# A wide job for one expert of a top-2-of-8 mixture, computed in plain fp32 beside the split matmuls

**Trace summary.** One profiled execution on the slowest core, in us unless ns is written; L12 is line 12 of the kernel. 1 busy time (PEld: TensorE's weight loads), 2 busy tenths in 40 slices (PEclk: granted clock), 3 DMA queues, 4 the chain that ended last, 5 costly groups with the idle time before them and its releaser, 6 DMA issues.

```text
span 1994.1 us, 26704 instructions
## 1 busy us (share of the span) xinstructions
PE 1923.5 (96%) x9678; PEld 1571.9 (79%) x9678; DVE 1437.8 (72%) x1298; ACT 1127.6 (57%) x941; POOL 45.8 (2%) x46
## 2 busy tenths in 40 slices
PE   4999999999999999989999999999999999999996
PEld 2678777787888897778888888888888888888885
DVE  4454744445455546678898998989889898998995
ACT  3231433444433445467676776767677677676773
POOL 0000120000000003000000000000000000000000
PEclk8999999999999999999999999999999999999998
DMA  9643598767753353559999999999999999999992
GB/s 325 227 172 106 190 316 296 250 232 256 271 190 127 129 205 80 179 201 393 333 383 344 365 362 333 384 344 362 362 341 376 339 369 361 338 378 342 372 355 83
DMA packets 290984, 566.98 MB, mean 284 GB/s; under 512 B 33378, under 2 KB 79136, under 8 KB 290912
## 3 DMA queue, kind: packets, MB, share of 16 engines
q1 hardware_dynamic: 289696, 561.95, 79.0%
q0 software_dynamic: 1216, 4.02, 0.5%
HBM read 560.87 MB, written 5.04 MB: 284 GB/s over the span
## 4 chain that ended last, share of the span: by engine, by line
PE 91%; DVE 3%; issue 1%; ACT 1%; SPq 1%; DMA 1%; DVEq 1%; POOL 0%; ACTq 0%
PE pg L1471 19%; PE pg L1473 18%; PE pg L1472 18%; PE py L1471 9%; PE py L1473 9%; PE py L1472 9%; PE turn_mix L1459 2%; PE py L1780 2%; PE turn_mix L1800 1%; PE turn_mix L1466 1%; DVE lo_gu L871 1%; SPq L407 1%; DMA raw_gu<-in_w_mod_dram 1%; PE turn_mix L1525 1%; DVE scr L906 1%
## 5 line engine op out<-in xcount | busy, mean ns | idle before, releaser
L871 DVE TENSOR_TENSOR lo_gu<-raw_gu,hi_gu 128x2048 fp32r<-128x2048 f32 x330 | 743.4, 2288 | 226.9 <-ACT hi_gu L537 224.7
L537 ACT ACTIVATE hi_gu<-raw_gu 128x2048 fp32r<-128x2048 f32 x330 | 615.9, 1909 | 158.3 <-DMA raw_gu<-in_w_ff_up_dram 73.3
L1471 PE MATMUL pg<-hi_gu,a_hi 128*128 128x512 f32 x1368 | 543.6, 397 | 7.2 <-DVE a_lo L921 2.9
L1473 PE MATMUL pg<-lo_gu,a_hi 128*128 128x512 f32 x1368 | 534.2, 390 | 0.0
L1472 PE MATMUL pg<-hi_gu,a_lo 128*128 128x512 f32 x1368 | 533.0, 390 | 0.0
L879 DVE TENSOR_TENSOR lo_d<-raw_d,hi_d 128x2048 fp32r<-128x2048 f32 x148 | 339.2, 2292 | 55.3 <-ACT hi_d L552 55.3
L552 ACT ACTIVATE hi_d<-raw_d 128x2048 fp32r<-128x2048 f32 x148 | 282.6, 1910 | 151.3 <-PE py L1473 151.3
L1471 PEld LDWEIGHTS pg<-hi_gu,a_hi 128*128 128x128 f32 x1368 | 257.0, 188 | 70.5 <-issue 17.5
L1473 PEld LDWEIGHTS pg<-lo_gu,a_hi 128*128 128x128 f32 x1368 | 256.7, 188 | 55.3
L1472 PEld LDWEIGHTS pg<-hi_gu,a_lo 128*128 128x128 f32 x1368 | 257.3, 188 | 50.5
L1471 PE MATMUL py<-hi_d,hT 128*128 128x512 f32 x680 | 267.4, 393 | 5.0 <-DVE lo_d L879 5.0
(11 more groups left out here) (274 smaller groups left out, 1674.1 us busy)
## 6 DMA issues: line engine op xcount, KB each, us to landing
raw_gu<-in_we_gate_dram SPq DMA_DIRECT2D x252, 512.0 KB, 5.7
raw_gu<-in_we_up_dram SPq DMA_DIRECT2D x252, 512.0 KB, 6.4
raw_d<-in_we_down_dram SPq DMA_DIRECT2D x126, 1024.0 KB, 7.4
raw_gu<-in_w_mod_dram SPq DMA_DIRECT2D x96, 512.0 KB, 5.8
raw_gu<-in_w_ff_gate_dram SPq DMA_DIRECT2D x44, 512.0 KB, 7.7
raw_gu<-in_w_ff_up_dram SPq DMA_DIRECT2D x44, 512.0 KB, 8.6
raw_d<-in_w_ff_down_dram SPq DMA_DIRECT2D x22, 1024.0 KB, 10.4
raw_gu<-in_w_qkv_dram SPq DMA_DIRECT2D x40, 512.0 KB, 4.9
```

The source lines that it names most:

```text
L537: act.activation(dst[:, 4 * h:4 * h + 4, :], raw_gu[:, u.raw_slot, 4 * h:4 * h + 4, :], ACT.Copy).then_inc(gu_hi, 1)
L871: dve.tensor_tensor(lo_[:, k, :], raw_gu[:, u.raw_slot, k, :], hi_[:, k, :].bitcast(F32), ALU.subtract).then_inc(gu_lo, 1)
L1471: pe.matmul(dst, a[0], b[0], start=first, stop=False)
L1473: return pe.matmul(dst, a[0], b[1], start=False, stop=last)
```

**Timings so far.**

| | before |
|---|---|
| median of three runs | 1997.4 us |
| profiled execution | 1995.9 us, span 1994.1 us |
| PE (TensorE) busy | 1923.5 us, 96% |
| PEld (its weight loads) | 1571.9 us, 79% |
| DVE (VectorE) busy | 1437.8 us, 72% |
| ACT (ScalarE) busy | 1127.6 us, 57% |
| DMA | 566.98 MB, mean 284 GB/s |
| granted TensorE clock, mean | 0.987 |

**Computes.**

```python
def moe_swiglu(h, w_router, we_gate, we_up, we_down):   # 8 experts, D_FF_EXPERT = 3584
    t = h.reshape(-1, D_MODEL)                          # 256 tokens
    logits = (t @ w_router).astype(jnp.float32)
    top_v, top_i = lax.top_k(logits, TOP_K)             # TOP_K = 2
    gates = jax.nn.softmax(top_v, axis=-1)
    comb = jnp.sum(jax.nn.one_hot(top_i, N_EXPERTS) * gates[..., None], axis=1)
    out = jnp.zeros_like(t)
    for e in range(N_EXPERTS):
        out = out + comb[:, e:e + 1] * (jax.nn.silu(t @ we_gate[e]) * (t @ we_up[e])) @ we_down[e]
    return out
```

**Change tried.** The tables are made while job 0 runs. They name the widest of experts 1 to 7 and swap it into job 1. An expert counts as overfull only above 128 tokens, for the widest one above 160. Job 1 takes 128 tokens of its expert as before, and its next 32 tokens beside them: their products use the raw fp32 weights as moving data and 32 tokens as the stationary side, four matmuls at a time in four groups of 32 output rows, each over 256 columns. For this job a raw buffer is free only when TensorE has read it too. The 32 extra results are combined during job 2. Jobs 1 and 2 have code of their own; the rest stays a loop. In all jobs the gather and the combine go through one bank in smaller pieces, at more places of a pair.

```diff
@@ -39,6 +39,8 @@
 CAP = P
 OVER = (TOPK * T) // (CAP + 1)
 JOBS = NE + OVER
+EXT = 32
+WIDE = 1
 ZW = GRID * (GRID + 1)
 NDR = 2 * WINR - 1
 NDC = 2 * WINC - 1
@@ -169,12 +171,13 @@
...
+        hx = colsA[:, :]
+        xgx = late[:, 0:2, :].rearrange("p a b -> p (a b)").rearrange("p (k t) -> p k t", k=KD)
+        hxt, yxs = hnat[:, 0, :].rearrange("p (b n) -> p b n", b=2), aT_flat[:, 0:D]
+        backx = late[:, 0:2, :]
+        pickx = poolw[:, 0:2, :]
...
+        gux, yx, hxT = pm[:, 0:T], py[:, 0, 0:T], pm[:, T:T + P]
...
+            def load_wide_gu(k, e):
+
+                sp.wait_ge(x_up, C + k // 2)
+                load_cols(gu1(k, WIDE), (ge, ue)[k % 2][e, k % STEPSE // 2])
+
+            def load_wide_down(k, e):
+                sp.wait_ge(d_used, d1(WIDE, k - 1).n + C)
+                load_down(d1(WIDE, k), de[e, k % STEPSE])
...
+            load_main(0, 0)
             sp.wait_ge(r_jobs, C + 1)
-            over = sp.value_load(jint[0:1, 4:5], min_val=0, max_val=OVER)
-            with sp.If(over > 0):
-                with sp.Fori(0, over) as r:
-                    e_cur = sp.value_load(jint[0:1, bass.ds(r, 1)], min_val=0, max_val=NE - 1)
-                    e = sp.value_load(jint[0:1, bass.ds(r + 1, 1)], min_val=0, max_val=NE - 1)
-                    load_cross(r + (NE - 1), e, e_cur)
-                    load_main(r + NE, e)
-            e_last = sp.value_load(jint[0:1, bass.ds(over, 1)], min_val=0, max_val=NE - 1)
+            over = sp.value_load(jint[0:1, JOBS:JOBS + 1], min_val=0, max_val=OVER)
+            e = sp.value_load(jint[0:1, 1:2], min_val=0, max_val=NE - 1)
+            load_cross(0, e, 0)
+            for k in range(2, STEPSE, 2):
+                for u in (k, k + 1):
+                    load_wide_gu(u, e)
+                for u in (k - 2, k - 1):
+                    load_wide_down(u, e)
+            e_next = sp.value_load(jint[0:1, 2:3], min_val=0, max_val=NE - 1)
+            for u in (STEPSE, STEPSE + 1):
+                load_wide_gu(u, e_next)
+            for u in (STEPSE - 2, STEPSE - 1):
+                load_wide_down(u, e)
+            for k in (2, 3):
+                load_cols(gu1(k, WIDE + 1), (ge, ue)[k % 2][e_next, 1])
+            for k in (0, 1):
+                sp.wait_ge(d_used, d1(WIDE + 1, k - 1).n + C)
+                load_down(d1(WIDE + 1, k), de[e_next, k])
+            load_main(2, e_next, 1)
+            with sp.Fori(0, over + (NE - 3)) as j:
+                e_cur = sp.value_load(jint[0:1, bass.ds(j + 2, 1)], min_val=0, max_val=NE - 1)
+                e = sp.value_load(jint[0:1, bass.ds(j + 3, 1)], min_val=0, max_val=NE - 1)
+                load_cross(j + 2, e, e_cur)
+                load_main(j + 3, e)
...
+            def wide_turned(s):
+                act.wait_ge(x_tr, C + s + 1)
+                if s >= 2:
+                    act.wait_ge(d_used, d1(WIDE, 2 * s - 2).n + C)
+                act.activation(hxt[:, s % 2, :], hxT, ACT.Copy).then_inc(x_ht, 1)
+
+            def wide_silu(s):
+                act.wait_ge(x_up, C + s + 1)
+                if s:
+                    act.wait_ge(x_tr, C + s)
+                act.activation(hx, gux[:, 0:P], ACT.Silu).then_inc(x_sil, 1)
...
+                    if behind:
+                        act.wait_ge(x_zero, C + 1)
+                        for g in range(4):
+                            rows_ = slice(EXT * g, EXT * g + EXT)
+                            ins = act.activation(yxs[rows_, g * T:g * T + T], yx[rows_, :], ACT.Copy)
+                        ins.then_inc(x_ysb, 1)
...
+            def tables_widest():
+                dve.memset(widest, 0.0)
+                dve.tensor_reduce(st[:, 20:21], counts[:, 1:NE], AXX, ALU.max)
+                dve.drain()
+                dve.tensor_scalar(widest[:, 1:NE], counts[:, 1:NE], st[:, 20:21], None, ALU.is_equal)
+                dve.drain()
+                dve.tensor_tensor(cmp8, widest[:, None, :].to_broadcast([P, NE, NE]), low8[:, :, :], ALU.mult)
+                dve.drain()
+                dve.tensor_reduce(small[:, 5, :], cmp8, AXX, ALU.add)
+                dve.drain()
+                dve.scalar_tensor_tensor(out=widest, in0=small[:, 5, :], scalar=0.0, in1=widest, op0=ALU.is_equal, op1=ALU.mult)
...
+                dve.tensor_scalar(small[:, 4, :], small[:, 4, :], CAP + 0.5, None, ALU.is_gt)
...
+            def wide_multiplied(s):
+                dve.wait_ge(x_sil, C + s + 1)
+                dve.tensor_tensor(hx, gux[:, P:T], hx, ALU.mult).then_inc(x_f, 1)
...
+                if first and s in (1, 2, 3):
+                    (tables_widest, tables_swapped, tables_over)[s - 1]()
...
+            def gather(j, h, bank):
+                if h == 0:
+                    pe.wait_ge(j_pick, j + (C + 1))
+                for kt in range(4 * h, 4 * h + 4):
+                    for tt in range(TT):
+                        mm = pe.matmul(bank[:, (kt % 4) * P:(kt % 4) * P + P], xn[:, tt, kt * P:kt * P + P],
+                                       pick[:, tt, :], start=tt == 0, stop=tt == TT - 1)
+                mm.then_inc(j_gat, 1)
+
+            def wide_gather():
+                pe.wait_ge(x_pick, C + 1)
+                for kt in range(KD):
+                    for tt in range(TT):
+                        mm = pe.matmul(py[:, 0, kt * EXT:kt * EXT + EXT], xn[:, tt, kt * P:kt * P + P],
+                                       pickx[:, tt, 0:EXT], start=tt == 0, stop=tt == TT - 1)
+                mm.then_inc(x_gat, 1)
+
+            def wide_up(s):
+
+                for k in (2 * s, 2 * s + 1):
+                    u = gu1(k, WIDE)
+                    for half in range(2):
+                        pe.wait_ge(gu_land[u.raw_slot][half], u.uses * 32)
+                if s == 0:
+                    pe.wait_ge(x_mod, C + 1)
+                else:
+                    pe.wait_ge(x_ht, C + s)
+                for kt in range(KD):
+                    for g in range(4):
+                        mm = pe.matmul(gux[32 * g:32 * g + 32, :].rearrange("p (u n) -> p u n", u=2), xgx[:, kt, :],
+                                       raw_gu[:, :, kt, g * P:g * P + P], start=kt == 0, stop=kt == KD - 1)
+                mm.then_inc(x_up, 1)
+
+            def wide_turn(s):
+                pe.wait_ge(x_f, C + s + 1)
+                pe.transpose(hxT, hx, ident[:, :]).then_inc(x_tr, 1)
+
+            def wide_down(k):
+                pe.wait_ge(x_ht, C + k // 2 + 1)
+                u = d1(WIDE, k)
+                for f in range(2):
+                    c_ = 2 * (k % 2) + f
+                    for g in range(4):
+                        mm = pe.matmul(yx[32 * g:32 * g + 32, :], hxt[:, k // 2 % 2, c_ * EXT:c_ * EXT + EXT], raw_d[:, u.slot, f, g * T:g * T + T],
+                                       start=k == 0 and f == 0, stop=k == STEPSE - 1 and f == 1)
+                return mm
...
-            def down_unit(j, k):
+            def down_unit(j, k, wide=False):
                 down_ready(j, k)
                 for nh in range(2):
                     mm = down(j, k, nh)
+                if wide:
+                    mm = wide_down(k % STEPSE)
                 mm.then_inc(d_used, 1)
 
-            def gates_back(j):
+            def gates_back(j, bank):
                 for tt in range(TT):
-                    mm = pe.transpose(pm[:, tt * P:tt * P + P], pick[:, tt, :], ident[:, :])
+                    mm = pe.transpose(bank[:, tt * P:tt * P + P], pick[:, tt, :], ident[:, :])
                 mm.then_inc(j_bt, 1)
 
-            def combine(j, tt):
-
-                if tt == 0:
+            def combine(j, n, behind=False):
+                nh, tt = n // 2, n % 2
+                cols_ = slice(nh * 512, nh * 512 + 512)
+                pe.wait_ge(j_acc, j * 4 + (C + n))
+                if n == 0:
                     pe.wait_ge(j_ylo, j + (C + 1))
                     pe.wait_ge(j_back, j + (C + 1))
-                else:
-                    pe.wait_ge(j_acc, j * 2 + (C + 1))
-                for nh in range(2):
-                    cols_ = slice(nh * 512, nh * 512 + 512)
-                    pe.matmul(py[:, nh, :], back[:, tt, :], y_hi[:, cols_], start=True, stop=False)
-                    mm = pe.matmul(py[:, nh, :], back[:, tt, :], y_lo[:, cols_], start=False, stop=True)
+                if behind and n == 0:
+                    pe.wait_ge(x_ysb, C + 1)
+                    pe.wait_ge(x_back, C + 1)
+                pe.matmul(py[:, 1, :], back[:, tt, :], y_hi[:, cols_], start=True, stop=False)
+                mm = pe.matmul(py[:, 1, :], back[:, tt, :], y_lo[:, cols_], start=False, stop=not behind)
+                if behind:
+                    mm = pe.matmul(py[:, 1, :], backx[:, tt, :], yxs[:, cols_], start=False, stop=True)
                 mm.then_inc(j_comb, 1)
 
-            def pair(j, s, first, last):
+            def pair(j, s, first=False, last=False, wide=False, behind=False):
                 lagged = s or not first
```

(138 more changed lines are left out.)

78 lines of the change are left out of this document (47 added, 31 removed).

**After the run.** Faster: a run takes 3.4% less time than it did.

The new kernel takes 1930.4 us (median of four runs, 1928.88 to 1931.22) against 1997.6 us of the kernel before in the same rounds: ratio 0.9662, 95% interval 0.9648 to 0.9675. It is 67 us faster.

What follows compares the result with a forecast made beforehand. The prediction took TensorE to set the pace in the expert stage, memory a close second. Its sum, -123.4 - 1.5 + 77 + 4.5 + 6 + 6 = -31 us, gave 1966 us, range 1943 to 1990.

Steps and rivals of the forecast that it cites:

- The ninth job goes: Expert stage: if the overfull expert is among 1 to 7 and holds at most 160, -123.4 us and 44 MB of loads.
- The wide products: Job 1: 672 plain fp32 records on TensorE's path, paced by weight loads at 0.09 to 0.14 us, 60 to 94 us, middle 77.
- Extra gather, combine, transposes: Extra gather about 4.5 us, below 5.34 of a whole one; four fp32 combine matmuls and a few transposes, about 6 us.
- New waits: 6 us where raw buffers are held until TensorE has read them; the next pair's 17 us of loads still fit.
- Tables: The tables leave the head of job 0, worth 1 to 2 us; -1.5 us in the sum.
- The way to slower: Overfull expert is expert 0 or holds over 160 tokens: nine jobs stay plus wide work, about 2090 us; slower 0.10.

Runs made afterwards that it cites:

- the few wide matmuls: New kernel with nearly all wide weight matmuls left out, 64 records in place of 672, raw buffers still released by TensorE's reading: 1918.6 us.

**Why the prediction was wrong in its size.**

The main cause of the result: one job of nine is no longer run, and the plain fp32 work that replaces it costs less than half a job. With eight jobs and no wide work, the overfull expert's tokens beyond 128 left out, the kernel before took 1875.7 us in place of 1996.7 us, by the spans 123.2 us less. The new kernel's span is 56.2 us above that one's. The difference is the measured 67 us.

- **The ninth job goes.** Forecast: -123.4 us, one period, if the overfull expert is among 1 to 7 and holds at most 160 tokens. Right: 224 gate loads are left of 252, and the period was worth 123.2 us. That memory was 99% busy as well took nothing away, since the job's loads went with it. Which expert was overfull, and by how much, no row of the kernel before told; that the condition held was a bet that came off.
- **The wide products.** Forecast: 672 records at 0.09 to 0.14 us, 60 to 94 us, middle 77, on the ground that each record costs its weight load. This is the step that failed. On the chain they take 38.2 us, 54 ns a record for gate and up and 62 ns for down. Both prices came from earlier matmuls of the kernel before that are 32 wide as well, and were taken as a distance from the first to the last start over the number of records. The 0.14 us was that of the router's, with two waits for input inside, 0.59 and 0.62 us; within a burst its eight loads had taken 0.26 us together, and its granted clock was 0.50 (1.2 GHz), where the wide bursts had 1.00 (2.4 GHz). The 0.09 us came from the modulation's, with twice the columns and four column groups that start together: three rounds in 1.33 us, 0.11 us a record, and half of that for half the columns, 55 ns. So that row bore the right price. It was read as a weight load because a load lasts about as long (110 to 140 ns). With the same matmuls ordered one column group after the other a burst took 11.43 us in place of 3.45, and the kernel 1986.8 us. At 110 ns a load, whatever the order, both orders would have taken about 7 us. With other tokens loaded side by side nothing changed (1929.1 us). So columns set the pace, 0.216 us for a record of 256 in one group, and four groups share it. This error of 39 us is the size of the whole miss of 36 us.
- **Extra gather, combine, transposes.** Forecast 4.5 + 6 us; measured 3.7 + 4.1 + 1.9 us and less than half a microsecond of other transposes. Right.
- **New waits.** Forecast 6 us for buffers that are held longer; measured 2.9 us of waits of TensorE in jobs 1 and 2. Another 3 us went to the first full-width matmuls behind the bursts, which the forecast did not name, so that the total is right by luck. The reason given, that 17 us of loads fit into a pair of some 29 us, misses what happens. A raw buffer of the wide job is released only when TensorE has read it; that delays each down load. On ScalarE and VectorE the next up weights stand behind that load, and behind these the wide hidden values, so the delay reaches TensorE. With the few wide matmuls, ScalarE was seen to wait 6.95 us for one such load. In the new kernel most of this delay is covered by the wide matmuls. With 608 of the 672 records left out the kernel still took 1918.6 us, 12 us less and not 37, and TensorE waited for 18.4 us; with the buffers also released early it took 1896.4 us.
- **Tables.** Forecast 1.5 us saved by making the tables during job 0. Not shown: the head up to job 0 was 1.1 us shorter, 932.8 against 933.9 us, but in the five other kernels with the same tables it lasted 934.0 to 938.0 us.
- **The way to slower**, an expert 0 or one above 160 tokens, did not come about.

With the products at their measured price the sum reads -123.4 - 1.5 + 38 + 4.5 + 6 + 6 = -70 us, beside the measured -67 us.

**What to carry to other kernels.**

A price for a small matmul is read from inside one burst, from start to start on the chain or from a burst's busy time over its count, with the waits between bursts left out and the granted clock of that burst looked up; a duration of a weight load beside it proves nothing, as loads of different column groups overlap. Where a few rows overflow a full tile, a narrow product with four column groups beside the weights already on chip can cost less than half of one more pass over them: here 56 us against 123 us. And before such an addition is made cheaper, look at what it covers: here 15.5 of 36.8 us of matmul time came back as waits when the matmuls were left out.

**What the runs showed of the hardware.**

- Plain fp32 products with 32 output rows, 128 deep and 256 columns wide, in four column groups: 54 ns a record, two records a matmul, a round of four groups in 0.216 us. With eight matmuls in a row on one group: 0.216 us from record to record inside the group, 0.18 us on average (11.43 / 64), as neighbouring groups overlap at their borders. The granted clock was 1.00 in both bursts.
- Weight loads of 110 ns each into four column groups: 64 in 3.18 us, 50 ns apart.
- The first full-width matmul behind a burst in column groups takes 0.43 us on the chain, the next ones 0.23 to 0.24 us.
- The same kind of product over 512 columns (the modulation's): a round of four groups in 0.44 us (1.33 / 3), at a granted clock of 1.00.
